# Pooling mixer carried across tiles in a streaming trunk layer: a re-timed order of the same work

## The chip, the cores and the metric

The kernel runs on all 8 cores of one Trainium2 chip, each core on its own part of the input and with no exchange between them. The metric is the device time in microseconds (us) of the slowest core. The kernel before takes 929.4 us (median of two runs, 929.09 and 929.7).

## What is computed

One layer of a hybrid trunk over 2 streams of 16384 frames with 1024 channels, and 32 short running streams of 32 frames with caches. Cut to what matters:

```python
hn   = rmsnorm(h) * g_mix
proj = hn @ w_in                       # 1024 -> 3072: hA, bA, cA, zA, vB, zB (512 each)
# mixer A (4 chunks of 128 channels)
u  = cA * hA
yA = bA * (conv3(u) + bias) * silu(zA)
# mixer B (4 groups of 128 channels, windows 2, 4, 8, 16)
pooled = trailing_mean(vB, window) - vB
yB = (pooled @ pool_w[g]) * pool_scale * silu(zB)
h = h + concat(yA, yB) @ w_out
h = h + (p @ w_ple) * sigmoid(rmsnorm(h) @ w_gate)
y = rmsnorm(h) * g_final               # also: the last 2 rows of u and 15 rows of vB as states
```

## The kernel before

A core has 8 prompt tiles of 512 frames (i = 0 to 7; NPS is 8) and one sample tile of 128 frames (i = 8); a tile has sub-tiles of 128 frames (four, and one in the sample tile). A program in Python writes out each engine's instructions in the order in which S.op is called, and adds semaphore waits for the data that an instruction reads or overwrites. Nothing is reordered afterwards: each engine works through its own list, and an instruction that waits holds up all behind it on that engine. So the place at which a step is written in the program is the subject here.

The loop over a tile has eight stages, `order`: A0, B0, A1, B1, A2, B2, A3, B3 (index gi). Stage A runs `mixer_A`: four projection chunks (L430, 8 matmuls of 512 columns each), a copy of UP (L457), the product (L460), SiLU (L464), the convolution (L467 on ScalarE, L469 and L472 on VectorE), the product with the last chunk (L476) and POOL's product into yT (L479). Stage B runs `mixer_B_front`: two chunks, a copy of VP (L508), SiLU (L511), then a chain of adds, doubling the window each time (L517, L523, L529, L534; on VectorE for groups 0 and 1, on POOL for groups 2 and 3), the pooled difference into tB (`s_pooled`, L540) and a copy of the history (`s_hist`). `mixer_B_back` of that group comes one stage later: it finishes the chain, issues the pooling matmul (L576, into one of four FB banks of PSUM) and writes the group's part of yT (L579). For group 3 it comes at the end of the tile, ahead of stage A0 of the next.

Between the mixers of tile i the outputs of tile i-1 are written, sub-tile by sub-tile: `emit_O_wout` in stages 0 to 3 (output projection L645, which reads all of yT; residual add L660 and a norm), `emit_O_tr2` in stages 2 to 5 (transposes of hn, copied by VectorE into hn2T), `emit_O_gate` in stages 3 to 6 (gate matmuls L681, tanh L688, embedding matmuls L694, product L700), and `emit_O_fin` after it: POOL's add (L720), ScalarE's Square (L724), VectorE and POOL for the inverse root (L728, L732), the scaling (L736), and the store. In the same stages the next tile is normed and transposed (`emit_N_norm`, `emit_N_tr`: Square L407, L409 on VectorE, the power L411 on POOL, scaling L413, transposes L420, copy L425 into hnT); sub-tile 0 in stages 0 and 1, sub-tiles 1 to 3 from stage 4 to stage 7.

Steps of a chain (`add_chain`) are not written at once. The first one is, and each later one when `tick()` is called: after every projection chunk, every L645 and L681 group and every pooling matmul. Each tick writes the next step of every open chain. `finish` writes the rest of a chain.

The frames lie in 9 slots (`xh`, NXB). A load into a slot is issued by `try_loads` as soon as the store from that slot has been issued; both are on SP's queue, and the load waits there for the store to be complete. All weights pass through four staging buffers (the last slot, th, and both halves of yT1): loaded there, then scaled or cast into place. For w_in that is `emit_win_group` (L351), two of three on VectorE and one on POOL. Loads that share the semaphore "misc" are waited for together: whoever needs one waits for all of them, gfin and icnt among them.

Of the kernel before, what the change touches and what calls it, by code (L numbers as in the profile page):

```python
# [122 lines left out]
def build(NPS):  # L123
# [35 lines left out]
    with es:  # L159
# [3 lines left out]
        def psum(name, shape, dt):  # L163
# [48 lines left out]
        sems = {e: es.enter_context(nc.semaphore("s_" + e)) for e in Sched.ENGS}  # L212
        dma_names = ([f"ldx{i}" for i in range(NXB)] + [f"ldp{i}" for i in range(NPB)]
                     + [f"sty{i}" for i in range(NXB)] + [f"stg{i}" for i in range(4)]
                     + ["misc", "halo", "statep", "states", "cache"])
        dma_sems = {n: es.enter_context(nc.semaphore("d_" + n)) for n in dma_names}
        S.total_wait.add("misc")
        S.total_wait.add("cache")
# [85 lines left out]
                ldstate["next"] += 1  # L304

        try_loads(limit=4)
        S.op("sp", lambda e: e.dma_start(out=gfin[:], in_=gfin_in), writes=["gfin"], dma="misc")
        S.op("sp", lambda e: e.dma_start(out=icnt[:], in_=icnt_in), writes=["icnt"], dma="misc")
        emit_pload(0)
        emit_pload(1)  # L310
# [32 lines left out]
        def emit_win_group(gidx):  # L343
            if gidx >= len(chunk_groups):
                return
            for cc in chunk_groups[gidx]:
                eng = "dve" if win_ctr[0] % 3 != 2 else "pool"
                win_ctr[0] += 1

                def consume(v, keys, cc=cc, eng=eng):  # L350
                    S.op(eng, lambda e: e.tensor_tensor(out=winb[:, :, cc * 128:(cc + 1) * 128], in0=v, in1=gmix_b,  # L351
                                                        op=ALU.mult),
                         reads=keys + ["prm"], writes=[("winb", cc)])
                stage(w_in[cc].rearrange("p (k n) -> p k n", k=8), (8, 128), consume)
# [138 lines left out]
        def mixer_B_front(g, tile):  # L493
# [58 lines left out]
            for a_ in range(0, len(adds), 2):  # L552
                grp = adds[a_:a_ + 2]
                stages.append(lambda grp=grp: [f_() for f_ in grp])
            stages.append(s_pooled)
            def s_hist():
                if tile["kind"] == "p":
# [149 lines left out]
        def emit_O_fin(i, j):  # L707
# [42 lines left out]
                s3()  # L750
                s4()

            return add_chain([s00, s0, s12, s34])

        emit_halo_front()
        emit_N_norm(0, 0)
# [7 lines left out]
        emit_win_group(0)  # L764
        emit_win_group(1)
        emit_poolw_stage()
        try_loads(limit=8)

        order = [("A", 0), ("B", 0), ("A", 1), ("B", 1), ("A", 2), ("B", 2), ("A", 3), ("B", 3)]
        for i in range(NT):  # L770
            tile = tile_desc(i)
            if i == NPS:
                emit_cache_loads()
            pendB = None
            for gi, (kind, c) in enumerate(order):
                deferred = []
                if i == 0:
                    emit_win_group(gi + 2)
                    if kind == "A":
                        emit_halo_A(c)  # L780
                    else:
                        emit_halo_B(c)
                if kind == "A":
                    mixer_A(c, tile)
                else:
                    par = mixer_B_front(c, tile)
                if pendB is not None:
                    mixer_B_back(pendB[0], tile, pendB[1])
                    pendB = None
                if kind == "B":  # L790
                    pendB = (c, par)
                if i == 0:
                    for k in {2: (0, 1, 2, 3), 3: (4, 5, 6, 7)}.get(gi, ()):
                        emit_wout_stage(k)
                    for k in {4: (0, 1, 2, 3), 5: (4, 5, 6, 7)}.get(gi, ()):
                        emit_wgate_stage(k)
                    if gi == 6:
                        emit_wple_stage(0)
                        emit_wple_stage(1)
                    if gi == 7:  # L800
                        try_loads()
                if i >= 1:
                    ns = nsub(i - 1)
                    if 0 <= gi - 3 < ns:
                        emit_O_gate(i - 1, gi - 3)
                        deferred.append((i - 1, gi - 3))
                    if 0 <= gi - 2 < ns:
                        emit_O_tr2(i - 1, gi - 2)
                    if gi < ns:
                        emit_O_wout(i - 1, gi)  # L810
                if i + 1 < NT:
                    nn = nsub(i + 1)
                    for (jn, g_norm, g_tr) in ((0, 0, 1), (1, 4, 5), (2, 5, 6), (3, 6, 7)):
                        if jn < nn:
                            if gi == g_tr:
                                emit_N_tr(i + 1, jn)
                    for (jn, g_norm, g_tr) in ((0, 0, 1), (1, 4, 5), (2, 5, 6), (3, 6, 7)):
                        if jn < nn:
                            if gi == g_norm:
                                emit_N_norm(i + 1, jn)  # L820
                for (di, dj) in deferred:
                    emit_O_fin(di, dj)
            mixer_B_back(pendB[0], tile, pendB[1])
        last = NT - 1
        for j in range(nsub(last)):
            emit_O_wout(last, j)
            emit_O_tr2(last, j)
            emit_O_gate(last, j)
            emit_O_fin(last, j)
        while chains:  # L830
            tick()

# [112 lines left out]
```

How the kernel before makes its waits and increments, by code:

```python
    def emit(self, eng, engine, sems, dma_sems):  # L94
        known = {}
        for rec in self.ops[eng]:
            waits = {}
            for (de, di) in rec["keep"]:
                drec = self.ops[de][di]
                if drec["dma"] is not None:
                    key = ("dma", drec["dma"])
                    val = drec["dma_val"]
                    if drec["dma"] in self.total_wait:
                        val = self.dma_count[drec["dma"]]
                else:
                    key = ("eng", de)
                    val = drec["sig_val"]
                if val > waits.get(key, 0):
                    waits[key] = val
            for key, val in waits.items():
                if known.get(key, 0) >= val:
                    continue
                known[key] = val
                sem = dma_sems[key[1]] if key[0] == "dma" else sems[key[1]]
                engine.wait_ge(sem, val)
            ins = rec["fn"](engine)
            if rec["dma"] is not None:
                ins.then_inc(dma_sems[rec["dma"]], 16)
            elif rec["signal"]:
                ins.then_inc(sems[eng], 1)
# [732 lines left out]
            @block.sync  # L853
            def _(e):
                S.emit("sp", e, sems, dma_sems)
                for n, v in final_waits:
                    e.wait_ge(dma_sems[n], v)
```

## Time and profile before

| what | value |
|---|---|
| median of two runs | 929.4 us |
| the profiled execution's own time | 928.4 us |
| its span on the slowest core (core 1) | 925.9 us |
| spans of the 8 cores | 921.6 to 925.9 us |
| mean granted TensorE clock of the cores | 0.900 to 0.905 |
| TensorE busy | 710.3 us (77%) |
| VectorE, ScalarE, POOL busy | 377.6, 345.0, 274.8 us |

The profiled execution is one execution, taken on the slowest core. A row of the timeline gives the start and length in us, the engine, the line, the operation, out<-in, the count, and in brackets the idle time of the engine before it with what released it. PE is TensorE, DVE VectorE, ACT ScalarE, POOL GpSimd, SPq the DMA queue of SyncE. L576 is line 576 of the kernel before. The granted clock is a share of 2.4 GHz; the engine runs at 1.2 or 2.4 GHz, so values between 0.5 and 1 are mixtures of both.

### The profile page before, as it was taken

What the parts mean: (1) busy time and instruction counts of PE and PEld (TensorE: products, weight loads), DVE (VectorE), ACT (ScalarE), POOL (GpSimd) and SP (SyncE); (2) the same over time, 40 slices, a digit from 0 to 9 for tenths busy, and PEclk for the clock granted to TensorE, in tenths of its full rate; (3) what the DMA queues carried; (4) which work ended last, traced back from release to release, by engine and by line L of the source; (5) the groups of instructions that cost most, each with busy time, mean ns of one, the idle gap of its engine ahead of it and who ended that gap; (6) DMA issues with size and microseconds to landing.
All of it is one profiled execution on the core that took longest, in us unless ns stands there. A gap on an engine that the chain in (4) does not pass through costs nothing.

```text
span 925.9 us, 11406 instructions; the slowest of 8 cores (921.6 to 925.9 us)
## 1 busy us (share of the span) xinstructions
PE 710.3 (77%) x3650; PEld 331.0 (36%) x3650; DVE 377.6 (41%) x636; ACT 345.0 (37%) x574; POOL 274.8 (30%) x301
## 2 busy tenths in 40 slices
PE   0437468998699769986997699888997799768643
PEld 0213133443344324432443244333443344334321
DVE  0235423544354425443454434533544354424421
ACT  4114462443254424442444343443443253313411
POOL 0231142144313432244125412442143313511421
PEclk9968788999899879997998899988999899969977
DMA  7366840012101210021002120211012100130110
GB/s 222 120 236 225 266 154 12 1 46 92 69 1 46 91 63 7 34 75 68 31 5 87 46 69 1 83 54 69 1 55 82 58 12 24 47 42 9 48 47 23
DMA packets 31098, 62.92 MB, mean 68 GB/s; under 512 B 12336, under 2 KB 17072, under 8 KB 31040
## 3 DMA queue, kind: packets, MB, share of 16 engines
q1 hardware_dynamic: 31040, 62.21, 20.4%
q8 instruction: 29, 0.48, 0.2%
q14 instruction: 29, 0.24, 0.1%
HBM read 44.72 MB, written 17.48 MB: 67 GB/s over the span
## 4 chain that ended last, share of the span: by engine, by line
PE 58%; POOL 12%; issue 10%; DVE 7%; DMA 7%; ACT 5%; SPq 1%; DVEq 0%; ACTq 0%; POOLq 0%
PE FB L430 30%; PE TB L645 12%; PE TB L681 9%; PE TR L420 3%; DVE th L700 3%; POOL sB L523 3%; POOL xh L720 2%; POOL sA L517 2%; POOL sA L529 2%; ACT th L688 2%; PE TB L694 2%; DMA yT<-w_in 1%; DMA th<-w_in 1%; POOL stat L411 1%; POOL sB L534 1%
## 5 line engine op out<-in xcount | busy, mean ns | idle before, releaser
L430 PE MATMUL FB<-hnT,winb 128*128 128x512 bf16 (+1 forms) x1728 | 391.7, 387 | 33.0 <-DVE UP L594 17.0
L430 PEld LDWEIGHTS FB<-hnT,winb 128*128 128x128 bf16 x1728 | 168.7, 104 | 229.3 <-issue 83.4
L407 ACT ACTIVATE hn<-xh 128x1024 bf16<-128x1024 f32 x66 | 69.5, 1053 | 215.8 <-DVE xh L660 164.6
L645 PE MATMUL TB<-woutb,yT 128*128 128x512 bf16 x528 | 125.9, 391 | 4.2 <-DVE xh L660 1.8
L681 PE MATMUL TB<-wgb,hn2T 128*128 128x512 bf16 x528 | 123.1, 387 | 1.7 <-DVE hn2T L425 1.7
L479 POOL TENSOR_TENSOR yT<-tA 128x512 bf16<-128x512 f32 (+1 forms) x36 | 43.2, 1200 | 246.5 <-DVE tA L476 162.2
L420 PE MATMUL TR<-idb,hn 128*128 128x128 bf16 (+1 forms) x536 | 46.6, 238 | 88.5 <-ACT hn L413 46.7
L720 POOL TENSOR_TENSOR xh<-xh,th 128x1024 f32<-128x1024 f32 x33 | 77.4, 2347 | 103.2 <-DVE th L700 103.2
L411 POOL TENSOR_TENSOR stat<-stat,nh 128x1 f32<-128x1 f32 (+1 forms) x67 | 37.6, 560 | 175.4 <-DVE stat L409 171.2
L413 ACT ACTIVATE hn<-xh,stat 128x1024 bf16<-128x1024 f32 x66 | 74.6, 1141 | 33.7 <-POOL stat L411 33.7
L645 PEld LDWEIGHTS TB<-woutb,yT 128*128 128x128 bf16 x528 | 51.8, 100 | 67.8 <-issue 13.9
L681 PEld LDWEIGHTS TB<-wgb,hn2T 128*128 128x128 bf16 x528 | 52.2, 99 | 66.1 <-issue 7.3
L420 PEld LDWEIGHTS TR<-idb,hn 128*128 128x128 bf16 (+1 forms) x536 | 38.0, 106 | 104.5 <-issue 95.4
L700 DVE SCALAR_TENSOR_TENSOR th<-th,TB 128x512 f32<-128x512 f32 x66 | 42.4, 683 | 60.1 <-PE TB L694 40.9
L688 ACT ACTIVATE th<-TB 128x512 f32<-128x512 f32 x66 | 35.8, 594 | 75.7 <-PE TB L681 75.7
L457 ACT ACTIVATE UP<-FB 128x512 f32<-128x512 f32 (+1 forms) x36 | 19.9, 553 | 111.2 <-PE FB L430 71.5
L576 PE MATMUL FB<-tB,pwb 128*128 128x512 bf16 (+1 forms) x36 | 15.0, 416 | 58.3 <-DVE tB L540 42.7
L724 ACT ACTIVATE th<-xh 128x1024 f32<-128x1024 f32 x33 | 34.6, 1049 | 64.8 <-POOL xh L720 64.8
L460 DVE TENSOR_TENSOR UP<-FB,UP 128x512 f32<-128x512 f32 (+1 forms) x36 | 23.3, 648 | 71.0 <-PE FB L430 57.5
L694 PE MATMUL TB<-wpb,pT 128*128 128x512 bf16 x132 | 39.2, 378 | 15.7 <-ACT th L688 15.7
L736 DVE SCALAR_TENSOR_TENSOR xh<-xh,stat,gfin_sb 128x1024 f32<-128x1024 f32 x33 | 47.2, 1431 | 8.3 <-POOL stat L732 8.2
L660 DVE TENSOR_TENSOR xh<-TB,xh 128x512 f32<-128x512 f32 x66 | 45.3, 686 | 3.4
(64 smaller groups left out, 535.6 us busy)
## 6 DMA issues: line engine op xcount, KB each, us to landing
xh<-xp SPq DMA_DIRECT2D x32, 512.0 KB, 3.5
yp<-xh SPq DMA_DIRECT2D x32, 512.0 KB, 2.7
yT<-w_in SPq DMA_DIRECT2D x11, 512.0 KB, 6.8
pin<-pp SPq DMA_DIRECT2D x32, 128.0 KB, 3.3
xh<-w_in SPq DMA_DIRECT2D x7, 512.0 KB, 5.2
th<-w_in SPq DMA_DIRECT2D x6, 512.0 KB, 6.2
yT<-w_out SPq DMA_DIRECT2D x4, 512.0 KB, 6.5
yT<-w_gate SPq DMA_DIRECT2D x4, 512.0 KB, 5.1
```

The costliest lines, as they stand in the source:

```text
L407: lambda: S.op("act", lambda e: e.activation(out=hn[h][0:ntok, :], in_=x_ap, func=AF.Square, accum_out=ss), reads=xkeys, writes=[("st", c) ...
L411: S.op("pool", lambda e: e.tensor_tensor(out=ss, in0=ss, in1=nh[0:ntok, :], op=ALU.pow), reads=[("st", c), "nh"], writes=[("st", c)])),
L413: lambda: S.op("act", lambda e: e.activation(out=hn[h][0:ntok, :], in_=x_ap, func=AF.Copy, scale=ss), reads=xkeys + [("st", c)], writes=[( ...
L420: S.op("pe", lambda e, k=k: e.transpose(out=TR[:, k * 128:k * 128 + ntok], in_=src_tile[0:ntok, k * 128:(k + 1) * 128], identity=idb[0:nto ...
L430: S.op("pe", lambda e, k=k: e.matmul(FB[b][:, 0:n], lhsT=winb[:, k, c * 128:(c + 1) * 128], rhs=src_ap[:, k, :], start=(k == 0), stop=(k = ...
L645: S.op("pe", lambda e, k=k, hf=hf, b=b: e.matmul(TB[b][:, :], lhsT=yT[par][:, k, j * 128:(j + 1) * 128], rhs=woutb[:, k, hf * 512:(hf + 1) ...
L681: S.op("pe", lambda e, k=k, hf=hf, b=b: e.matmul(TB[b][:, :], lhsT=hn2T[q][:, k, :], rhs=wgb[:, k, hf * 512:(hf + 1) * 512], start=(k == 0 ...
L688: S.op("act", lambda e, hf=hf, b=b: e.activation(out=th[tq][:, hf * 512:(hf + 1) * 512], in_=TB[b][:, :], func=AF.Tanh, scale=0.5), reads= ...
L694: S.op("pe", lambda e, k=k, hf=hf, b=b: e.matmul(TB[b][:, :], lhsT=pT[pslot][:, k, :], rhs=wpb[:, k, hf * 512:(hf + 1) * 512], start=(k == ...
L700: S.op("dve", lambda e, hf=hf, b=b: e.scalar_tensor_tensor(out=th[tq][:, hf * 512:(hf + 1) * 512], in0=th[tq][:, hf * 512:(hf + 1) * 512], ...
L720: S.op("pool", lambda e: e.tensor_tensor(out=x_ap, in0=x_ap, in1=th[0][:], op=ALU.add), reads=xkeys + [("th", 0, 0), ("th", 0, 1)], writes ...
L736: S.op("dve", lambda e: e.scalar_tensor_tensor(out=x_ap, in0=x_ap, scalar=ss, in1=gfin[:], op0=ALU.mult, op1=ALU.mult), reads=xkeys + [("s ...
```

## The change

The change writes steps at other places; all arithmetic stays. Lines of the kernel after are one lower than those of before up to about L550, and one higher behind (L540 is L539 there, L576 is L577, L736 is L737). Its parts:

- `pendB` is no longer emptied at a tile's end: the back of group 3 is written after stage A0 of the next tile. The loop gets one more turn (i = NT) that has no tile, which writes the last back and the outputs of the sample tile, in place of a block of its own. Ahead of the cache loads of the sample tile all open chains are written out.
- POOL's add chains get an empty step ahead of `s_pooled`, and `emit_O_fin` gets one between POOL's add and ScalarE's Square.
- All w_in steps are on VectorE. gfin has a semaphore of its own and is loaded in stage 6 of tile 0. Of the four x loads ahead of tile 0 one stays, and three follow in stage 2.

```diff
-        S.op("sp", lambda e: e.dma_start(out=gfin[:], in_=gfin_in), writes=["gfin"], dma="misc")
...
-                eng = "dve" if win_ctr[0] % 3 != 2 else "pool"
+                eng = "dve"
...
+            if aeng == "pool":
+                stages.append(lambda: None)
             stages.append(s_pooled)
...
-            return add_chain([s00, s0, s12, s34])
+            return add_chain([s00, lambda: None, s0, s12, s34])
...
-        try_loads(limit=8)
+        try_loads(limit=5)
...
-        for i in range(NT):
-            tile = tile_desc(i)
+        pendB = None
+        for i in range(NT + 1):
+            tile = tile_desc(i) if i < NT else None
             if i == NPS:
+                while chains:
+                    tick()
                 emit_cache_loads()
-            pendB = None
...
                 if pendB is not None:
-                    mixer_B_back(pendB[0], tile, pendB[1])
+                    mixer_B_back(pendB[0], pendB[2], pendB[1])
                     pendB = None
-                if kind == "B":
-                    pendB = (c, par)
+                if tile is not None and kind == "B":
+                    pendB = (c, par, tile)
...
+                    if gi == 2:
+                        try_loads(limit=8)
                     if gi == 6:
                         emit_wple_stage(0)
                         emit_wple_stage(1)
+                        S.op("sp", lambda e: e.dma_start(out=gfin[:], in_=gfin_in), writes=["gfin"], dma="gfin")
...
-            mixer_B_back(pendB[0], tile, pendB[1])
-        last = NT - 1
-        for j in range(nsub(last)):
-            emit_O_wout(last, j)
-            emit_O_tr2(last, j)
-            emit_O_gate(last, j)
-            emit_O_fin(last, j)
+                if tile is None:
+                    tick()
```

What stands where, before and after, at three places of a steady tile.

TensorE at the border of two tiles, before: the last two chunks of B3, the transposes of hn for the next tile, the pooling matmul of group 3, A0 of the next tile, and the first output projection.

```order
L430 MATMUL FB<-hnT,winb 128x512 x16
L420 MATMUL TR<-idb,hn 128x128 x8
L576 MATMUL FB<-tB_0,pwb 128x512
L430 MATMUL FB<-hnT,winb 128x512 x32
L645 MATMUL TB<-woutb,yT 128x512 x16
```

The same place after.

```order
L429 MATMUL FB<-hnT,winb 128x512 x16
L419 MATMUL TR<-idb,hn 128x128 x8
L429 MATMUL FB<-hnT,winb 128x512 x32
L577 MATMUL FB<-tB_0,pwb 128x512
L646 MATMUL TB<-woutb,yT 128x512 x16
```

The pooling matmul has changed places with the 32 matmuls of A0, and stands right ahead of the output projection.

VectorE at the same border, before: from the last hnT copy to the residual adds of the first output projection.

```order
L425 COPY hnT<-TR 128x8x128
L540 SCALAR_TENSOR_TENSOR tB_0<-sB,VP 128x512
L736 SCALAR_TENSOR_TENSOR xh<-xh,stat,gfin_sb 128x1024
L579 SCALAR_TENSOR_TENSOR yT<-FB,prm_sb,tB_0 128x512
L460 TENSOR_TENSOR UP<-FB,UP 128x512
L469 SCALAR_TENSOR_TENSOR tA_0<-UP,prm_sb,tA_0 128x512
L472 SCALAR_TENSOR_TENSOR tA_0<-UP,prm_sb,tA_0 128x512
L476 TENSOR_TENSOR tA_0<-FB,tA_0 128x512
```

The same place after.

```order
L424 COPY hnT<-TR 128x8x128
L729 TENSOR_SCALAR stat<-stat 128x1
L737 SCALAR_TENSOR_TENSOR xh<-xh,stat,gfin_sb 128x1024
L459 TENSOR_TENSOR UP<-FB,UP 128x512
L539 SCALAR_TENSOR_TENSOR tB_0<-sB,VP 128x512
L468 SCALAR_TENSOR_TENSOR tA_0<-UP,prm_sb,tA_0 128x512
L471 SCALAR_TENSOR_TENSOR tA_0<-UP,prm_sb,tA_0 128x512
L475 TENSOR_TENSOR tA_0<-FB,tA_0 128x512
L580 SCALAR_TENSOR_TENSOR yT<-FB,prm_sb,tB_0 128x512
```

L540 has moved behind L736 and L460, and the write of yT (L579) from ahead of A0's vector work to behind all of it.

VectorE from stage A2 to stage B2, before: the norm sums (stat), A2's vector work, the product of the gate (L700, th), the copy hn2T, and the scaling of two finished sub-tiles (L736).

```order
L728 TENSOR_SCALAR stat<-stat 128x1
L460 TENSOR_TENSOR UP<-FB,UP 128x512
L736 SCALAR_TENSOR_TENSOR xh<-xh,stat,gfin_sb 128x1024
L469 SCALAR_TENSOR_TENSOR tA_0<-UP,prm_sb,tA_0 128x512
L472 SCALAR_TENSOR_TENSOR tA_0<-UP,prm_sb,tA_0 128x512
...
L736 SCALAR_TENSOR_TENSOR xh<-xh,stat,gfin_sb 128x1024
L540 SCALAR_TENSOR_TENSOR tB_0<-sA,VP 128x512
L700 SCALAR_TENSOR_TENSOR th<-th,TB 128x512 x2
L425 COPY hn2T<-TR 128x1024
L425 COPY hnT<-TR 128x8x128
```

The same place after.

```order
L459 TENSOR_TENSOR UP<-FB,UP 128x512
L729 TENSOR_SCALAR stat<-stat 128x1
L468 SCALAR_TENSOR_TENSOR tA_0<-UP,prm_sb,tA_0 128x512
L471 SCALAR_TENSOR_TENSOR tA_0<-UP,prm_sb,tA_0 128x512
L737 SCALAR_TENSOR_TENSOR xh<-xh,stat,gfin_sb 128x1024
...
L737 SCALAR_TENSOR_TENSOR xh<-xh,stat,gfin_sb 128x1024
L701 SCALAR_TENSOR_TENSOR th<-th,TB 128x512 x2
L424 COPY hn2T<-TR 128x1024
L424 COPY hnT<-TR 128x8x128
L539 SCALAR_TENSOR_TENSOR tB_0<-sA,VP 128x512
```

L736 of stage A2 has moved behind L469 and L472, and L540 of stage B2 behind both copies. On ScalarE the Square L724 has moved behind the next copy (L457 or L508) and the scaling L413, at each of the four sub-tiles of a tile.

## Rows read from the trace of the kernel before

**Rows 1.** The page: the chain by engine (its share of the span), and one group of instructions.

```profile
PE 58%; POOL 12%; issue 10%; DVE 7%; DMA 7%; ACT 5%; SPq 1%; DVEq 0%; ACTq 0%; POOLq 0%
...
L724 ACT ACTIVATE th<-xh 128x1024 f32<-128x1024 f32 x33 | 34.6, 1049 | 64.8 <-POOL xh L720 64.8
```

**Rows 2.** Windows: start:end, length, busy of PE, PEld, DVE, ACT, POOL; clock, DMA.

```profile
152.55:733.00 580.45, 499.58 (x2474) 230.26 (x2473) 256.23 (x427) 232.30 (x386) 188.91 (x210) 0.93 0.14 49
...
239.00:248.24 9.24, 9.17 (x34) 3.71 (x34) 2.55 (x4) 2.06 (x4) 1.12 (x1) 0.77 0.45 158
```

**Rows 3.** Waits of PE, 163.84 to 744.21: us in total, times, longest.

```profile
PE FB L576 <- DVE tB L540: 26.3, 6, 4.8
PE TR L420 <- DVE hn2T L425: 22.2, 6, 3.7
PE TR L420 <- ACT hn L413: 17.5, 6, 2.9
```

**Rows 4.** Timeline of PE in tile 1.

```profile
213.28 1.01 PE L420 MATMUL TR<-idb,hn 128*128 128x128 bf16 x8 [3.71 <-DVE hn2T L425]
...
234.05 0.61 PE L420 MATMUL TR<-idb,hn 128*128 128x128 bf16 x8 [2.92 <-ACT hn L413]
...
239.07 0.58 PE L576 MATMUL FB<-tB,pwb 128*128 128x512 bf16 x1 [4.41 <-DVE tB L540]
...
239.45 8.95 PE L430 MATMUL FB<-hnT,winb 128*128 128x512 bf16 x32
```

**Rows 5.** Timeline of DVE beside A0 of tile 2.

```profile
240.04 0.75 DVE L579 SCALAR_TENSOR_TENSOR yT<-FB,prm_sb,tB 128x512 bf16<-128x512 f32 x1
...
249.88 0.69 DVE L476 TENSOR_TENSOR tA<-FB,tA 128x512 f32<-128x512 f32 x1
```

**Rows 6.** Timeline of tile 1, stages A2 and B2.

```profile
193.50 1.27 DVE L736 SCALAR_TENSOR_TENSOR xh<-xh,stat,gfin_sb 128x1024 f32<-128x1024 f32 x1
...
194.85 0.34 SPq L741 DMA_DIRECT2D yp<-xh  x1
...
195.97 0.75 DVE L472 SCALAR_TENSOR_TENSOR tA<-UP,prm_sb,tA 128x512 f32<-128x512 f32 x1
...
197.58 0.33 SPq L285 DMA_DIRECT2D xh<-xp  x1
...
200.89 1.06 ACT L407 ACTIVATE hn<-xh 128x1024 bf16<-128x1024 f32 x1 [1.06 <-DMA xh<-xp]
...
206.40 1.98 DVE L736 SCALAR_TENSOR_TENSOR xh<-xh,stat,gfin_sb 128x1024 f32<-128x1024 f32 x1 [0.81 <-POOL stat L732]
...
207.58 1.09 ACT L688 ACTIVATE th<-TB 128x512 f32<-128x512 f32 x2 [0.23 <-PE TB L681]
```

**Rows 7.** Timeline: a Square in tile 1; a store and its load in tile 2.

```profile
214.41 1.06 ACT L407 ACTIVATE hn<-xh 128x1024 bf16<-128x1024 f32 x1 [5.74 <-DMA xh<-xp]
...
304.15 0.34 SPq L741 DMA_DIRECT2D yp<-xh  x1
...
308.76 0.33 SPq L285 DMA_DIRECT2D xh<-xp  x1
```

**Rows 8.** The page's rate in 40 slices; timeline of the head.

```profile
GB/s 222 120 236 225 266 154 12 1 46 92 69 1 46 91 63 7 34 75 68 31 5 87 46 69 1 83 54 69 1 55 82 58 12 24 47 42 9 48 47 23
...
15.77 0.35 PE L420 MATMUL TR<-idb,hn 16*128 16x16 bf16 x8 [15.77 <-DMA icnt_sb<-icnt]
...
53.32 1.23 DVE L351 TENSOR_TENSOR winb<-yT,prm_sb 128x1024 bf16<-128x1024 f32 x1 [14.34 <-DMA yT<-w_in]
...
59.09 3.48 PE L430 MATMUL FB<-hnT,winb 128*128 128x512 bf16 x8 [11.44 <-DVE UP L594]
```

**Rows 9.** Timeline of PE at the end of tile 0.

```profile
143.28 0.59 PE L576 MATMUL FB<-tB,pwb 128*128 128x512 bf16 x1 [6.08 <-DVE tB L547]
```

**Rows 10.** Timeline of the sample tile, stage A3.

```profile
876.68 1.06 ACT L724 ACTIVATE th<-xh 128x1024 f32<-128x1024 f32 x1 [5.86 <-POOL xh L720]
...
878.14 0.26 PE L576 MATMUL FB<-tB,pwb 128*128 128x128 bf16 x1 [4.62 <-ACT UP L457]
```

More of the change, by code:

```diff
@@ L214, in build @@
                      + [f"sty{i}" for i in range(NXB)] + [f"stg{i}" for i in range(4)]
-                     + ["misc", "halo", "statep", "states", "cache"])
+                     + ["misc", "halo", "statep", "states", "cache", "gfin"])
         dma_sems = {n: es.enter_context(nc.semaphore("d_" + n)) for n in dma_names}
@@ L782, in build @@
                         emit_halo_B(c)
[L783 to L786, printed above, removed]
+                if tile is not None:
+                    if kind == "A":
+                        mixer_A(c, tile)
+                    else:
+                        par = mixer_B_front(c, tile)
                 if pendB is not None:
-                    mixer_B_back(pendB[0], tile, pendB[1])
+                    mixer_B_back(pendB[0], pendB[2], pendB[1])
                     pendB = None
-                if kind == "B":
-                    pendB = (c, par)
+                if tile is not None and kind == "B":
+                    pendB = (c, par, tile)
                 if i == 0:
```

## Prediction

> **What bounds the kernel now.** I read the page's chain first, then TensorE's waits, then the timeline of one tile, row by row. In the chain TensorE has 58% of the span, POOL 12%, ScalarE and VectorE little each [rows 1]: no engine is full, and the stages differ. The head ends at 152.55, with the first output projection; six tiles follow until 733. There TensorE is busy for 499.6 us of 580.45, 96.7 a tile, at a mean granted clock of 0.93 [rows 2]. Its waits over six tiles name three places [rows 3]: the pooling matmul L576 for tB (26.3 us, 6 times), transposes for the copy hn2T (22.2) and transposes for hn (17.5). That is 66 us, 11 a tile. Tile 1 (152.55 to 248.24, 95.7 us) shows them in order [rows 4]: 3.71 before 213.28 (stage B2), 2.92 before 234.05 (B3), 4.41 before L576 at 239.07. After the last two the clock is at 0.77 of full speed [rows 2], between its two levels, and the 32 matmuls of A0 take 8.95 us [rows 4]; at full clock they would take 0.77 x 8.95 = 6.9. So a tile has 11 us of waits and at least 2 of low clock: 13 us is about the most that another order can win in it.
>
> **What the change does per tile.** Times are tile 1's, lines those of before.
> *L576 of B3 goes behind A0.* Its 4.41 wait ends, and A0 can start as soon as hnT is there. But L645 of sub-tile 0 reads all of yT and comes right behind. The last part of yT is written by L579, which on VectorE now stands behind L469, L472 and L476 of A0. In before A0 started at 239.45, and L476 of that A0 ran from 249.88 to 250.57; with L579's 0.75 and a handover of 0.4 [rows 4, 5] yT is ready 11.9 after A0's start. L645 now waits for that; in before it started 8.8 after A0, at 248.24. So a new wait of 2.7 (3.1 less the pooling matmul) stands before L645, and all of TensorE's work is queued behind it. Of the 4.41, 1.3 are left, and more if A0 starts earlier.
> *L540 one tick later.* At B2 VectorE waited in L540 for POOL, with both L700 and the hn2T copy behind it; that made the 3.71. VectorE is free of it now, and what is late next decides.
> *L724 one tick later.* ScalarE no longer stands in L724 waiting for POOL's L720 (64.8 us in all [rows 1]) with L508 behind it. But L736, the last step of a finished sub-tile, comes later too. At A2 it ran at 193.50, ahead of L472. Now it follows L472, which ended at 196.72 [rows 6] and is itself 0.7 later, since L724 (1.05 [rows 1], less some idle time before it) runs ahead of L464 and L467. So L736 starts at 197.4, 3.9 later. The store follows L736 by 1.35 us, the load into the freed slot follows the store by 2.73, and that tile's Square L407 follows the load by 3.3 (194.85, 197.58, 200.89 [rows 6]). L407 thus starts at 204.8 instead of 200.89, and L508, L413, L724, L511 and L688 queue behind it on ScalarE. By their durations L688 starts at 209.5 instead of 207.58, and L736, after L728 and POOL's L732, runs from 210.2 to 211.5 or 212.2; before it ended at 208.4. Both L700 and the copy follow, and the transposes come at 213.9 instead of 213.28. **The 3.71 wait is not won: +0.6.**
> Both lengths of L736 are rows: 1.27 at 193.50, and 1.98 at 206.40 beside POOL's adds [rows 6]. It will stand beside L529 now; I take the middle, and the ends are 0.35 a tile to either side.
> The Trainium skill (SBUF — State Buffer, "SBUF: two separate sides") says that a VectorE instruction with two SBUF inputs and a GpSimd one exclude each other for the whole instruction. The trace agrees, with 1.98 beside 1.27. By that page L736 would have its long form in all six tiles, 2 us more in the sum.
> *The ring goes on.* L736 is now 3.5 later for the next sub-tile, so the next L407, which began at 214.41 when its load landed [rows 7], begins at 217.9. At A3 its followers on ScalarE (L457, L413 behind POOL's power, L724, L464, L467: 5.5 us) and VectorE (L469, L472: 1.7) put L736 at 225.1, its store at 226.4, the load at 229.2, the third L407 at 232.4. By the spacing of the same instructions in tile 1, L413 starts 2.2 later, and the transposes 1.4 after that: 236.0 instead of 234.05. A0 follows by 1.6, at 237.6 instead of 239.45, and L645 is at 237.6 + 11.9 = 249.5 instead of 248.24. **Each steady tile is 1.2 us longer: +7 over six.** Two of the three waits become waits for loads (some 5 us before 236 the longest), and one moves before L645; the clock stays low in A0. Bounds for a tile: -1 (A0 at full clock, L736 short) to +3.3 (low clock again in L645, rival 3).
>
> **Head.** gfin (0.52 MB) leaves the queue ahead of the first transposes, which wait until 15.77 for a load behind it. At the first slice's 222 GB/s it is worth 2.4 us at most [rows 8]; I take 2. Three x loads (1.57 MB) leave the place ahead of the w_in loads for which VectorE waits, and TensorE behind it 11.44 us before 59.09. At the third slice's 236 GB/s [rows 8] they are 6.7 us. They come back among the later weight loads, for which VectorE and ScalarE wait as well: I count back 4.7. The head gains 4; bounds +3 (all comes back, and a wait more) and -9. The eight winb steps that go from POOL to VectorE cost nothing while VectorE waits for those loads anyway (14.34 before 53.32 [rows 8]); without that cover they cost 8 x 1.23 = 10.
> At tile 0's end there is no ring yet: L576 waits 6.08 [rows 9]. A0 can start at about 138 instead of 143.7, and L645 11.9 (low clock) or 9.9 later, 148 to 150 instead of 152.55. I take -4 (-2.5 to -4.5).
>
> **End.** Ahead of the sample tile, UP waits for the cache loads. L736 no longer runs behind L540, so these loads start 4 us earlier. But L645 of tile 7's first sub-tile, which ran in that wait, now follows L576, which needs a PSUM bank that UP frees. Both come to about 834 for the second L645: 0 (-1 to +2). In the sample tile nothing is loaded, so there is no ring: L457 no longer stands behind L724, which waited 5.86 for POOL (876.68), and most of the 4.62 before 878.14 goes [rows 10]. POOL's adds at B3 start before L732. I take -5 (-3 to -7). The tail from the loop instead of a block of its own issues the same instructions: 0.
>
> **Sum.** -4 - 4 + 7 + 0 - 5 = -6. The profiled execution took 928.4 (span 925.9), so 922.4. The median of the runs lies 1.0 above it, at 929.4: 923 for a median.
>
> **Rivals.**
> 1. *The loads hide, and the waits are won.* If the x loads land before ScalarE reaches L407, L413 at B3 comes 1.15 earlier (L724 is no longer ahead of it), A0 starts at 234.4 and at full clock, and L645 at 234.4 + 9.9 = 244.3, 3.9 earlier. B2's copy, freed from L540, comes 2.4 earlier and spares 1.5 of low clock. That is 7.8 a tile: 929.4 - 47 - 13 = 869; with half of the tile's gain, about 893. For it: L540 and L724 are the waits that rows 1 and 3 name. Against it: L407 at 200.89 and 214.41 starts only when its load lands, already now.
> 2. *Slower: the ring stretches.* It has three store-to-load links in a row. One link in tile 2 took 4.6 instead of 2.7 (304.15, 308.76 [rows 7]). If stores take that long at all three, a tile has 5.7 more: 929.4 - 6 + 34 = 957. It decides from 4 us a tile on. Against it: the links of tile 1 are all near 2.7.
> 3. *The clock falls again in L645.* Its new wait of 2.7 stands right behind a slow A0. A0 lost 2.05 at 0.77; the same in L645, six times, gives 923 + 12 = 935. Against it: after 2.92 of waiting at 234.05 the eight transposes took 0.61, as they do elsewhere, where after 3.71 they took 1.01 [rows 4] (in two of the six tiles 1.01 here too, so I don't drop it). The Trainium skill (TensorE: Matmul & The Clock Gate, "What's actually happening") has half clock as the default, which activity lifts; the row at 0.77 agrees.
>
> **How the numbers follow.** My sum 0.58, rival 1 in whole or half 0.22, rival 2 0.08, rival 3 0.12. Two per cent (about what a measurement of this kernel can tell from no change) is 19 us: faster holds rival 1, slower holds rival 2, the rest is within. The bounds of the sum, taken together, give 906 to 941 for the likeliest case. Without the far part of rival 1 and without rival 2 the range is 901 to 941.
>
> **What would show it.** In the profile after: no wait at L576 of B3; 2 to 3 us of waiting at the first L645 of each tile for yT; L407 for x loads 3 to 6 us later; the hn2T wait still there, or part of it moved before L694 (ScalarE th). If L407 waits for no load, rival 1 holds; if loads are released over 4 us after their stores, rival 2; if the first L645 takes 5 us or more, rival 3. I am wrong if a steady tile differs from 97.9 by more than 3, or if the first L645 does not start at 145 +- 5.

## The result, and the profile after

The kernel after took 951.7 us (median of 11 runs, 944.6 to 1003.1), the kernel before 943.0 beside it (10 runs, 928.5 to 971.0): a ratio of 1.018, 95% interval 1.010 to 1.025. On a second chip (run e11 below) it was 938.9 against 932.2, ratio 1.006 (1.003 to 1.010). With 2% as the least that counts as a change, the first comparison leaves open whether the kernel after is slower, and in the second the two are the same; it is faster in neither. The forecast was 923, which is 6 below the 929.4 of before, and the first median lies outside its range. Of the 22 us between 929.4 and 951.7 the kernel before has 14 in that comparison too.

In the first comparison each run of the kernel after had at least one core at a mean granted clock of 0.885 or less, on the second chip 9 runs of 11 had none, so single cores are read below. Spans and clocks of the profiled execution:

```profile
core 0: 926.7 us, clock 0.908
core 1: 925.3 us, clock 0.910
core 2: 952.2 us, clock 0.878
core 3: 951.9 us, clock 0.876
core 4: 924.7 us, clock 0.913
core 5: 920.0 us, clock 0.913
core 6: 942.6 us, clock 0.881
core 7: 940.5 us, clock 0.888
```

Four cores have 920 to 927, about what the cores of before have (921.6 to 925.9). Cores 2, 3, 6 and 7 took 16 to 29 longer than the same cores of before. Windows of core 6, then of core 2 (start:end, length, busy of PE, PEld, DVE, ACT, POOL; clock, DMA):

```profile
255.00:305.00 50.00, 48.78 (x214) 21.17 (x213) 20.60 (x35) 16.57 (x28) 9.94 (x12) 0.81 0.06 22
```
```profile
255.00:305.00 50.00, 45.88 (x235) 21.53 (x238) 22.30 (x39) 22.34 (x37) 13.28 (x17) 1.00 0.07 22
```

In the same stretch core 6 is granted 0.81 and core 2 1.00. Core 6 is busier there, so this isn't the fall behind a pause that the prediction spoke of; its 16 matmuls take 4.37 where core 5 takes 3.62 for the same ones:

```profile
305.97 4.37 PE L682 MATMUL TB<-wgb,hn2T 128*128 128x512 bf16 x16
```
```profile
310.57 3.62 PE L682 MATMUL TB<-wgb,hn2T 128*128 128x512 bf16 x16
```

Windows of 5 us on core 6 between 255 and 305 show 0.81 as well. So this value is a level of its own, and no mixture of 1.2 and 2.4 GHz, as values between 0.5 and 1 were said to be above. From 555 to 605 the two have changed places (0.81 on core 2, 1.00 on core 6). The Trainium skill (TensorE: Matmul & The Clock Gate, "Seeing it yourself") has a peak-current limit that takes a whole die to 13/16 of the clock; 0.81 is 13/16. The trace agrees on the level, not on the extent: in this execution pairs of cores were held, not dies.

What the order itself does is read from cores 0, 1, 4 and 5, which had none of it, each against the same core of before: in before the cores reach the first output projection between 148.5 and 152.6, and the 152.55 of [rows 2, 4] is the latest of them. Core 5 before, then after; the six tiles, and the end from the first output projection of tile 7 on:

```profile
149.06:729.65 580.59, 499.75 (x2474) 230.25 (x2473) 256.06 (x427) 232.49 (x386) 188.88 (x210) 0.93 0.14 49
729.65:922.70 193.05, 138.88 (x783) 67.97 (x781) 72.80 (x136) 58.12 (x111) 50.62 (x50) 0.88 0.12 31
```
```profile
139.50:733.43 593.93, 504.87 (x2472) 231.80 (x2473) 258.63 (x426) 231.62 (x384) 183.14 (x211) 0.93 0.14 48
733.43:920.00 186.57, 134.30 (x782) 65.88 (x782) 74.50 (x133) 58.79 (x110) 49.08 (x50) 0.89 0.12 31
```

The first output projection starts at 139.50 instead of 149.06: -9.6. The six tiles take 593.9 instead of 580.6: +13.3, or 2.2 each. The end takes 186.6 instead of 193.1: -6.5. The sum is -2.7. On the four cores the spans change by +4.4, -0.6, +3.1 and -2.7, on average +1.1: head -7.5, six tiles +14.6, end -6.0.

Tile 1 of core 5 shows the steps. TensorE, as in [rows 4]:

```profile
197.26 0.81 PE L695 MATMUL TB<-wpb,pT 128*128 128x512 bf16 x3 [2.45 <-ACT th L689]
...
201.12 1.01 PE L419 MATMUL TR<-idb,hn 128*128 128x128 bf16 x8 [2.61 <-DVE hn2T L424]
201.93 9.44 PE L429 MATMUL FB<-hnT,winb 128*128 128x512 bf16 x32
...
224.79 1.01 PE L419 MATMUL TR<-idb,hn 128*128 128x128 bf16 x8 [4.36 <-ACT hn L412]
226.82 8.93 PE L429 MATMUL FB<-hnT,winb 128*128 128x512 bf16 x32 [1.01 <-DVE stat L729]
235.59 0.38 PE L577 MATMUL FB<-tB,pwb 128*128 128x512 bf16 x1
238.75 3.61 PE L646 MATMUL TB<-woutb,yT 128*128 128x512 bf16 x16 [2.78 <-DVE yT L580]
```

The pooling matmul L577 waits no more. At B2 (197 to 201) there are two waits, 2.45 for the tanh and 2.61 for hn2T, in place of one of 3.71; at B3 4.36 in place of 2.92; and the new one of 2.78 ahead of the output projection. The cause of the first three stands on ScalarE, on SP's queue and on VectorE:

```profile
191.71 1.06 ACT L406 ACTIVATE hn<-xh 128x1024 bf16<-128x1024 f32 x1 [4.94 <-DMA xh<-xp]
...
195.01 1.04 ACT L725 ACTIVATE th<-xh 128x1024 f32<-128x1024 f32 x1
...
196.53 1.07 ACT L689 ACTIVATE th<-TB 128x512 f32<-128x512 f32 x2
...
221.15 1.06 ACT L406 ACTIVATE hn<-xh 128x1024 bf16<-128x1024 f32 x1 [5.08 <-DMA xh<-xp]
```
```profile
185.69 0.34 SPq L742 DMA_DIRECT2D yp<-xh  x1
188.42 0.33 SPq L285 DMA_DIRECT2D xh<-xp  x1
199.26 0.34 SPq L742 DMA_DIRECT2D yp<-xh  x1
201.97 0.33 SPq L285 DMA_DIRECT2D xh<-xp  x1
```
```profile
197.21 1.97 DVE L737 SCALAR_TENSOR_TENSOR xh<-xh,stat,gfin_sb 128x1024 f32<-128x1024 f32 x1 [0.81 <-POOL stat L733]
199.11 1.27 DVE L701 SCALAR_TENSOR_TENSOR th<-th,TB 128x512 f32<-128x512 f32 x2
200.30 0.68 DVE L424 COPY hn2T<-TR 128x1024 bf16<-128x1024 bf16 x1
```

The store waits for L737, the load follows it by 2.7 as in [rows 6], the Square L406 waits for the load, and L725 and L689 stand in ScalarE's queue behind it: that is the 2.45. L737 follows L725 through the norm, and L701 and the copy hn2T stand behind it on VectorE: that is the 2.61. The Square at 221.15 waits 5.08 for the third load of the tile, and the 4.36 at B3 follows from it.

### The profile page after: what moved, and what is told of

Same layout as the page of the kernel before. It is cut to its first block, busy times and chain, and to the rows that moved or that the text cites. A ratio compares the mean times of both kernels' runs of the same rounds, so it can differ in the third digit from the quotient of the medians.

```text
span 952.2 us, 11295 instructions; the slowest of 8 cores (920.0 to 952.2 us)
## 1 busy us (share of the span) xinstructions
PE 729.0 (77%) x3580; PEld 336.6 (35%) x3650; DVE 392.4 (41%) x644; ACT 345.7 (36%) x574; POOL 254.6 (27%) x293
## 4 chain that ended last, share of the span: by engine, by line
PE 61%; DMA 11%; DVE 9%; issue 8%; ACT 7%; POOL 2%; SPq 1%; DVEq 0%; ACTq 0%; POOLq 0%
PE FB L429 31%; PE TB L646 14%; PE TB L682 10%; PE TR L419 4%; DMA xh<-xp 3%; DMA yT<-w_in 3%; DMA yp<-xh 2%; DVE th L701 2%; ACT hn L412 2%; ACT th L689 2%; PE TB L695 2%; DVE xh L737 1%; DVE winb L350 1%; DMA icnt_sb<-icnt 1%; ACT tA L466 1%
## 5 line engine op out<-in xcount | busy, mean ns | idle before, releaser
L429 PE MATMUL FB<-hnT,winb 128*128 128x512 bf16 (+1 forms) x1699 | 397.3, 393 | 38.7 <-ACT t16h L592 15.7
L406 ACT ACTIVATE hn<-xh 128x1024 bf16<-128x1024 f32 x66 | 69.6, 1054 | 320.4 <-DVE xh L661 202.7
L646 PE MATMUL TB<-woutb,yT 128*128 128x512 bf16 x505 | 131.9, 414 | 38.1 <-DVE yT L580 19.6
L419 PE MATMUL TR<-idb,hn 128*128 128x128 bf16 (+1 forms) x536 | 49.1, 246 | 90.3 <-ACT hn L412 57.7
L412 ACT ACTIVATE hn<-xh,stat 128x1024 bf16<-128x1024 f32 x66 | 75.0, 1147 | 49.5 <-POOL stat L410 45.5
L646 PEld LDWEIGHTS TB<-woutb,yT 128*128 128x128 bf16 x528 | 53.7, 105 | 96.1 <-issue 59.2
L419 PEld LDWEIGHTS TR<-idb,hn 128*128 128x128 bf16 (+1 forms) x536 | 40.0, 110 | 107.0 <-issue 99.6
L408 DVE TENSOR_SCALAR stat<-stat 128x1 f32<-128x1 f32 (+1 forms) x67 | 10.2, 153 | 132.1 <-ACT hn L406 127.8
L689 ACT ACTIVATE th<-TB 128x512 f32<-128x512 f32 x66 | 35.7, 593 | 68.8 <-PE TB L682 68.7
L701 DVE SCALAR_TENSOR_TENSOR th<-th,TB 128x512 f32<-128x512 f32 x66 | 42.3, 682 | 40.8 <-PE TB L695 26.0
L737 DVE SCALAR_TENSOR_TENSOR xh<-xh,stat,gfin_sb 128x1024 f32<-128x1024 f32 x33 | 52.1, 1578 | 13.9 <-POOL stat L733 13.9
L468 DVE SCALAR_TENSOR_TENSOR tA<-UP,prm_sb,tA 128x512 f32<-128x512 f32 (+1 forms) x36 | 25.5, 707 | 53.8 <-ACT tA L466 53.8
L424 DVE COPY pT<-TR 128x256 bf16<-128x256 bf16 x33 | 9.6, 292 | 87.4 <-PE TR L419 86.3
```

Source lines behind the costliest of these rows:

```text
L406: lambda: S.op("act", lambda e: e.activation(out=hn[h][0:ntok, :], in_=x_ap, func=AF.Square, accum_out=ss), reads=xkeys, writes=[("st", c) ...
L412: lambda: S.op("act", lambda e: e.activation(out=hn[h][0:ntok, :], in_=x_ap, func=AF.Copy, scale=ss), reads=xkeys + [("st", c)], writes=[( ...
L419: S.op("pe", lambda e, k=k: e.transpose(out=TR[:, k * 128:k * 128 + ntok], in_=src_tile[0:ntok, k * 128:(k + 1) * 128], identity=idb[0:nto ...
L429: S.op("pe", lambda e, k=k: e.matmul(FB[b][:, 0:n], lhsT=winb[:, k, c * 128:(c + 1) * 128], rhs=src_ap[:, k, :], start=(k == 0), stop=(k = ...
L646: S.op("pe", lambda e, k=k, hf=hf, b=b: e.matmul(TB[b][:, :], lhsT=yT[par][:, k, j * 128:(j + 1) * 128], rhs=woutb[:, k, hf * 512:(hf + 1) ...
L689: S.op("act", lambda e, hf=hf, b=b: e.activation(out=th[tq][:, hf * 512:(hf + 1) * 512], in_=TB[b][:, :], func=AF.Tanh, scale=0.5), reads= ...
```

## The experiments

The change has four parts that can be made alone: the carry of group 3's back, the empty step ahead of the Square L725 ("late Square"), the empty step ahead of the pooled difference of groups 2 and 3 ("late pooled difference"), and the head. Ratios are to the kernel before, run beside each, on four chips, so differences between experiments are taken from the ratios or from runs on one chip. The ratios of e1, e2, e4 and e7 lie within 2% of 1; these are read by their traces.

**e1, the carry alone** (the loop with `pendB` and the turn i = NT, put into before).

> Only the carry of group 3's back across tiles (and the turn of the loop without a tile). Theory (the parts as costed in the prediction, on cores whose clock is not disturbed): the wait at the pooling matmul of B3 goes, A0 starts right behind the transposes at about 234.7 instead of 239.45, yT is ready 11.9 later at 246.6 instead of 248.24: -1.6 a tile, -10 in all, and -4 at the border of tiles 0 and 1; about 915 on a core at a clock of 0.90 or more. Rival A (the wait only changes place, with the transposes later as well): 0 a tile, 925. Rival B (the carry, by giving TensorE a denser run of matmuls over the tile's border, is what brings pairs of neighbouring cores to a lower clock): at least one pair at 0.89 or lower in every run, while the kernel before on the same chip has runs with none.

945.2 us, ratio 1.015 (1.013 to 1.017): 14 us longer. The waits went as the theory says; the time did not. Two cores with the same waits, core 1 and core 2, tile 2 of each:

```profile
250.89:349.81 98.92, 86.02 (x412) 38.80 (x413) 42.69 (x71) 38.60 (x64) 31.91 (x36) 0.91 0.14 49
```
```profile
247.89:343.03 95.14, 82.09 (x413) 37.99 (x414) 43.65 (x71) 38.48 (x64) 31.75 (x36) 0.96 0.15 51
```

Core 1 is granted 0.91 and takes 98.9, core 2 0.96 and 95.1. The output projections at the start of these tiles:

```profile
250.89 5.08 PE L645 MATMUL TB<-woutb,yT 128*128 128x512 bf16 x16 [2.78 <-DVE yT L579]
```
```profile
247.89 3.61 PE L645 MATMUL TB<-woutb,yT 128*128 128x512 bf16 x16 [2.78 <-DVE yT L579]
```

Behind the same 2.78 one takes 5.08 and the other 3.61; A3 and A0 are longer on core 1 as well (9.47 and 9.86 instead of 8.11 and 8.75). This is rival 3 of the prediction, on core 1 in every tile, on core 2 in one, in 35 of the 48 tiles in all; no core came back from it within the six tiles. Cores end between 923 and 944, and the slowest is the metric. Rival B falls: three of the four runs had no core below 0.89.

**e2, the late Square alone.**

```diff
-            return add_chain([s00, s0, s12, s34])
+            return add_chain([s00, lambda: None, s0, s12, s34])
```

> Only the empty step between POOL's add and ScalarE's Square of a finished sub-tile. Theory (the ring): each store, x load and Square of the next tile comes 3 to 4 us later, Squares wait for loads of 4 us landing time, and a steady tile gets up to 2.5 us longer: +15 in the six tiles, -4 at the end: 936 on an undisturbed core. Rival A (the wait at B3's pooling matmul absorbs the later transposes): 0 a tile, 922. Rival B (ScalarE is freed from waiting for POOL and the step gains): -3 a tile, 905. Pairs of cores at a lower clock: as many as the kernel before shows on the same chip.

927.2 us, ratio 0.996 (0.994 to 0.998). Core 7, tile 2 and the end:

```profile
254.79:353.59 98.80, 84.08 (x413) 38.66 (x412) 42.52 (x72) 38.63 (x65) 30.12 (x35) 0.91 0.14 49
750.07:925.80 175.73, 132.99 (x783) 66.52 (x781) 72.00 (x136) 58.88 (x111) 48.91 (x50) 0.92 0.16 35
```

The tile is 2.1 longer than the 96.7 of before, as expected; the end is 17 shorter, not 4. The step costs where loads follow it and gains where none do.

**e3, the late pooled difference alone.**

```diff
+            if aeng == "pool":
+                stages.append(lambda: None)
             stages.append(s_pooled)
```

> Only the empty step ahead of the pooled difference of groups 2 and 3. Theory: at B2 VectorE no longer stands behind POOL's adds, the copy of hn2T comes 2.4 earlier, and the wait of 3.7 there falls by 2; the wait at B3's pooling matmul stays: -1 to -2 a tile, about 917 on an undisturbed core. Rival A: VectorE then waits later in the same stage, 0 a tile, 925. Pairs of cores at a lower clock: as many as the kernel before shows on the same chip.

903.5 us, ratio 0.971 (0.969 to 0.974): more than was expected. Core 3, tile 2, and stage A3 of tile 1:

```profile
245.53:338.00 92.47, 80.85 (x413) 37.25 (x412) 43.07 (x72) 38.39 (x65) 31.94 (x35) 0.96 0.15 52
```
```profile
211.75 0.61 PE L420 MATMUL TR<-idb,hn 128*128 128x128 bf16 x8 [1.55 <-DVE hn2T L425]
...
212.20 7.07 PE L430 MATMUL FB<-hnT,winb 128*128 128x512 bf16 x32
```

The hn2T wait falls from 3.71 to 1.55, and the 32 matmuls behind it take 7.07; behind 3.71 they took 7.99 and 9.62 in tiles 1 and 2 of before. Wait and clock together make a tile 4.3 shorter, where 1 to 2 were expected. On core 3 the end does not move (192.6); six of the cores have 189.1 to 189.7 there.

**e4, the head alone.**

> Only the head: gfin late and with a semaphore of its own, three x loads behind stage A1 of tile 0, all w_in steps on VectorE. Theory: the first output projection 4 to 5 us earlier than 152.55, nothing else: 921 on an undisturbed core. Rival A (the bytes all come back among the later weight loads): 0, 925. Rival B (all of the 9 us by which the kernel after reaches the first output projection earlier comes from here, and none from the carry): 917. Pairs of cores at a lower clock: as many as the kernel before shows on the same chip.

925.9 us, ratio 0.995 (0.993 to 0.997): -5, as the theory says.

**e5, the kernel after without the late Square.**

```diff
-            return add_chain([s00, lambda: None, s0, s12, s34])
+            return add_chain([s00, s0, s12, s34])
```

> The kernel after without the empty step between POOL's add and the Square L725. Theory: that step is what lengthens the ring of store, load and Square (alone it made a tile 98.7 to 99.1 instead of 96.7) and it takes back what the later pooled difference of B2 wins (alone 92.3 a tile): tiles of 91 to 93 here, the end 10 longer than in the kernel after, about 895. Rival A: the carry is what takes the gain back (its new wait for yT ahead of the first output projection): tiles of 95 to 99 and about 925. Rival B: it lies in the pair carry and late pooled difference only where the clock is low in the first output projection: tiles of 92 on some cores and 95 on others, about 910.

897.6 us, ratio 0.964 (0.962 to 0.967). One empty step is the difference between 939 to 952 and 898. The carry's 2.8 ahead of the output projection is still there (17.0 us in six tiles on the slowest core, core 4), and a tile there has 91.9 to 94.4.

**e6, late pooled difference and head.**

> Late pooled difference and the new head, no carry and no empty step ahead of the Square. Theory: the two add up, 903 - 5 = 898. Rival (the head's bytes come back once the tiles are shorter): 903.

898.3 us, ratio 0.965 (0.962 to 0.968). The two add up, and the carry (e5 has it, e6 doesn't) is worth nothing here.

**e7, the kernel after without the carry.**

> The kernel after without the carry: late pooled difference, late Square, new head. Theory: the late Square keeps its own price in the six tiles (+2.3 each) and its own gain at the end (-17), but destroys the gain of the late pooled difference, since the copy of hn2T comes late again: tiles near 98, 920. Rival A: the parts add up, 27 + 4 + 5 less than 930: 894. If this is near 894 and the kernel after near 927 on undisturbed cores, the carry alone loses 30.

923.4 us, ratio 0.992 (0.989 to 0.994). Beside e6 on the same chip the late Square alone makes the difference of 25 us: the gain of the late pooled difference is gone as soon as it stands beside it. Stage B2, core 6:

```profile
207.97 0.81 PE L695 MATMUL TB<-wpb,pT 128*128 128x512 bf16 x3 [2.99 <-ACT th L689]
...
211.84 1.01 PE L419 MATMUL TR<-idb,hn 128*128 128x128 bf16 x8 [2.61 <-DVE hn2T L424]
212.64 9.28 PE L429 MATMUL FB<-hnT,winb 128*128 128x512 bf16 x31
```

The same rows as in the kernel after: 2.99 and 2.61, and 9.28 for A3.

**e9 and e12, the x loads.** Is the late Square's price paid in load waits, or in the order on the engines? e9 is the kernel after, e12 is e5, each without the x loads into used slots:

```diff
+            if q >= NXB and i < NPS:
+                return
             S.op("sp", lambda e: e.dma_start(out=xh[:, slot, :], in_=xsrc), writes=[("xh", slot)], dma=f"ldx{slot}")
```

> The kernel after without the loads of prompt frames into a slot that has been used before (31 minus 8 of the x loads and their waits are left out, from the second sub-tile of tile 2 on): the Square L406 of the next tile then waits only for L737 of the sub-tile that had the slot, not for store and load. The empty step ahead of the Square L725 stays. Theory (the price of that step is paid over the ring: L737, store, load, Square, tanh L689, copy of hn2T): from tile 2 on L689 is no longer late, the hn2T wait falls from 2.6-3.2 to about 1.5, A3 takes 7.1 instead of 9.4, tiles of 92 or less instead of 99, about 885. Rival (the price is the order on VectorE and ScalarE itself, L737 behind the convolution and L725 behind the scaling): tiles stay at 97 to 99, about 925.

> The kernel without the empty step ahead of the Square L725 (897.6, tiles of 92 to 93), and also without the loads of prompt frames into slots used before (left out, with their waits, from the second sub-tile of tile 2 on). With the empty step, leaving these loads out made a tile 95.6 instead of 99. Theory (3.4 of the empty step's price are load waits, the rest is the order on ScalarE and VectorE: L725 behind the scaling L412, so L737 late ahead of the product L701): without the step the loads are hidden but for the wait of the last Square, tiles of 91 to 92.5, at most 1 shorter than with loads. Rival (loads cost 3.4 a tile whatever the order, and the step costs the same 6 to 7 on its own): tiles of 89, about 875.

910.8 us, ratio 0.976 (0.970 to 0.982), and 894.3, ratio 0.966 (0.960 to 0.972). In e9 most tiles have 95.6 instead of 99, in e12 92.2, as with loads. The expectation of e9 that A3 would be fast held only in part; stage B2 on VectorE, then TensorE:

```profile
489.22 1.97 DVE L739 SCALAR_TENSOR_TENSOR xh<-xh,stat,gfin_sb 128x1024 f32<-128x1024 f32 x1 [0.81 <-POOL stat L735]
491.12 1.27 DVE L703 SCALAR_TENSOR_TENSOR th<-th,TB 128x512 f32<-128x512 f32 x2
```
```profile
493.14 0.74 PE L421 MATMUL TR<-idb,hn 128*128 128x128 bf16 x8 [2.29 <-DVE hn2T L426]
493.67 8.66 PE L431 MATMUL FB<-hnT,winb 128*128 128x512 bf16 x32
```

(L739, L703 and L421 are L737, L701 and L419 there.) The scaling still ends later than the gate matmuls need: its Square stands behind the scaling L412 on ScalarE, and the product L703 stands behind it on VectorE with no gap. That leaves 2.29 instead of 1.55, and a slow A3. But not every tile of e9 has 95.6: on cores 1 and 7 the first three have 92.5 to 92.8. Two tiles of core 1, and the output projection with which each of them begins:

```profile
237.62:330.38 92.76, 82.30 (x413) 37.69 (x414) 43.04 (x71) 38.81 (x64) 30.46 (x36) 0.96 0.08 29
612.38:707.95 95.57, 85.11 (x413) 38.38 (x414) 43.00 (x71) 38.81 (x64) 30.44 (x36) 0.93 0.09 31
```
```profile
237.62 3.61 PE L648 MATMUL TB<-woutb,yT 128*128 128x512 bf16 x16 [2.78 <-DVE yT L582]
...
612.38 5.16 PE L648 MATMUL TB<-woutb,yT 128*128 128x512 bf16 x16 [2.78 <-DVE yT L582]
```

Both tiles have the same waits (2.28, 1.90, 2.78); the first has A0 at 8.67 and L648 at 3.61, the second 9.95 and 5.16. That is the whole 2.8 between them. The order is the same in both, so this is the clock of rival 3 again. Without loads the late Square thus costs less than 1 a tile where these two blocks stay fast (92.5 to 92.8 beside 92.2), and 3.4 where they do not. In the kernel after L646, the same matmuls, has 3.61 in 22 of the 24 tiles of the four cores above, and a tile has 99 all the same. So of the 7 us between 99 and 92 the loads hold 3.4 by most tiles of e9, and about 6 by those where L648 is as fast.

**e8 and e10, the back of group 3 inside A0.** The carry of e5, but A0 is handed `pendB`, and writes the pooled difference behind its first chunk and the matmul behind its second; e10 has the late Square for the last outputs only:

```diff
             bh = proj_chunk(c, src, skeys, n)
...
+            if back is not None:
+                finish(back[1][1])
             bc = proj_chunk(8 + c, src, skeys, n)
...
+            if back is not None:
+                mixer_B_back(back[0], back[2], back[1])
             bz = proj_chunk(12 + c, src, skeys, n)
...
-            return add_chain([s00, s0, s12, s34])
+            return add_chain([s00] + [lambda: None] * (i >= NPS - 1) + [s0, s12, s34])
```

> As the first of these four, but the back of group 3 is written inside A0 of the next tile: its pooled difference behind A0's first chunk, its matmul behind the second, its write of yT ahead of A0's convolution. That takes away what the first output projection waits for (yT behind A0's vector work) without bringing back the wait at B3's end. Theory: the new wait of 2.8 goes, the first output projection follows A0 without a gap, a tile has 87 to 89, and the time is 865 to 880. Rival (the pooled difference then waits for POOL's adds and holds up VectorE and the matmul behind A0's second chunk): a wait of 2 to 3 at the pooling matmul, tiles of 91, about 890.

> The kernel with group 3's back inside A0 (872.9, no empty step ahead of the Square), with that empty step only for the outputs of tile 7 and of the sample tile, where no x load follows. Theory: the tiles stay at 89, and the end (193 without the step, 175.7 with it where there was no carry, 185.9 with both) gets 7 to 17 shorter: 856 to 866. Rival (the end's gain came only from the block behind the last tile, which the carry has turned into a turn of the loop): 872.

872.9 us, ratio 0.938 (0.935 to 0.940), as its theory says, and 866.5, ratio 0.928 (0.923 to 0.934), at the upper edge of its theory: the fastest version here. The border of tiles 2 and 3 in e8, core 4:

```profile
321.55 0.38 PE L581 MATMUL FB<-tB,pwb 128*128 128x512 bf16 x1
321.77 3.62 PE L429 MATMUL FB<-hnT,winb 128*128 128x512 bf16 x16
325.22 3.62 PE L650 MATMUL TB<-woutb,yT 128*128 128x512 bf16 x16
```

Neither the pooling matmul nor the output projection waits. A tile of this core has 88.5 to 91.0.

**e11, the kernel after once more, on another chip.**

> The kernel after, unchanged, on this chip. Theory (its order costs nothing more than 925 to 930 on undisturbed cores; the pairs of cores at a clock of 0.88 that made 952 belong to the chip or the moment): 926 to 932, no pair under 0.89 in most runs, as with the kernel without the carry (923). Rival (the carry together with the empty step brings pairs of cores to a lower clock): 944 to 960 again with at least one pair at 0.89 or less in each run, while the kernel before on the same chip has none.

938.9 us, ratio 1.006 (1.003 to 1.010). Neither holds as written: the clocks are mostly undisturbed, but it is 7 above the theory. In the nine runs with every core above 0.89 the mean core has 928.5 (before: 926.0, ten runs) and the slowest 935.8 (before: 929.3). The slower cores have some tiles of 100 to 103; core 5 ahead of such a tile's end and behind it:

```profile
528.08 1.01 PE L419 MATMUL TR<-idb,hn 128*128 128x128 bf16 x8 [5.86 <-ACT hn L412]
...
542.65 4.96 PE L646 MATMUL TB<-woutb,yT 128*128 128x512 bf16 x16 [2.78 <-DVE yT L580]
```

A wait of 5.86 behind a late load and a low clock in L646 (4.96): the ring and rival 3, now and then, on one core or another. In the profiled execution L646 took more than 4.5 in 6 of 48 tiles.

## Why the prediction was wrong

Two steps failed: the term of the tiles, +7, which is half of what they cost, and the step from the sum of one core to the slowest of eight.

- **The wait at L576 goes, a new one of 2.7 stands ahead of the output projection.** Right: 2.78 in each tile.
- **The 3.71 at B2 is not won: +0.6, and the ring goes on.** Right in mechanism, and the point on which the whole result hangs. The rows are the ones named: store and load 2.7 apart, L406 waiting for the load, L689 late; the transposes come 0.9 later in the tile than before (61.6 instead of 60.7 from its start). e3 and e7 show the two halves of that step: the late pooled difference alone is worth 27 us, and the late Square takes it back.
- **A steady tile +1.2, +7 over six.** This is the term of the sum that failed by its size: +14.6 over six on the four cores without the 0.81 (13.3 to 16.6), 2.4 a tile. The sum took the order's delay at B2 and gave A3's clock no term, neither there nor where it could be won. On core 5 the 32 matmuls of A3 took 9.25 on average over the six tiles, 8.67 before, which is 0.6 of the 1.0 a tile by which the term fell short there; the rest is longer waiting. Rival 1 had both for B2 (2.4 of wait, 1.5 of clock; e3: 4.3 together) and was yet dismissed, with 0.22 in whole or half: the ring that speaks against it reached TensorE only with the late Square (in e3 the wait for hn at B3 is the 2.92 of before). The parts were never summed each by itself, where that would have come out.
- **Head -8.** The sum of head and border was -8, measured -7.5 on average (-4.9 to -9.6); e4 shows 5 of it in the time.
- **End -5.** Measured -6.0 on average. The sum hides two terms: the late Square alone gains 17 there (e2), and with the carry only 6 of it is left (e8 to e10: 6.4). Why the carry costs 11 there was not tried.
- **The sum of -6.** It did not come out even where the clock was undisturbed: +1.1 on average, by the term of the tiles. That core 5 ends at 920.0, near the forecast, is luck: its head is the earliest of the eight, and against its own 922.7 of before it gained 2.7.
- **From one core to the metric.** The prediction worked on one core of a kernel whose cores lay within 4 us, and put the spread of the cores at nothing. In the new order cores spread over 13 us (e11) to 21 us (e1), and the slowest of eight is what counts: on the second chip the mean core lost 2.5 and the slowest 6.5. Rival 3 is part of it (5.08 or 3.61 behind the same wait in e1), late loads are another (e11). It was priced for all tiles and cores alike and given 0.12; in the kernel after it came in 2 of the 24 tiles of the four cores and in 6 of 48 in e11, so that its 935 is near the second chip's 938.9 is luck too.
- **The first median.** 14 of the 29 us between it and the forecast lie in the base: the kernel before had 943.0 in that comparison, with six runs of ten at 942 or more, and what its cores were granted there is not on record. For the kernel after the profile shows cores at 0.81, which no step of the prediction had. That the order causes them is not shown, and e11 speaks against it. Why the cores of the first chip had it stays open.
- **Rival 2** (store to load 4.6 instead of 2.7) did not come: 2.7 in both links shown.
- **The range.** Added end to end, the bounds given reach 902 to 949, not 906 to 941; 951.7 lies outside of these too.

## What to carry to other kernels

Cost the parts of a re-timing one by one, and then in pairs, before adding them: here an empty step worth -27 us, another worth -4 and a head worth -5 made -8 together, because the second one delays the copy that the first one frees. In this kernel delaying a step by a tick was not free where something was released by it: look for the step whose end frees a slot for a store and a load, and try it ahead of the work that has time. When a wait is moved behind a block of work, look for a place inside the block: two chunks earlier, the same carry gained 25 us.

## What the runs showed of the hardware

- TensorE's granted clock can stay at 0.81 for 50 us and more on a pair of neighbouring cores, with the engine busy nearly all the time (48.78 of 50 us), while another pair is granted 1.00 in the same stretch. 16 matmuls of 512 columns then take 4.37 instead of 3.62.
- The price of a wait can be more than its length, and does not follow from the length alone. Behind waits of 1.55 the next 32 matmuls took 7.07 in every tile of e3, behind 2.29 8.48 to 8.76 in e9, behind 2.61 8.86 to 9.44 on the four cores of the kernel after, behind 3.71 7.99 to 9.65 in the kernel before. In e3 a wait shortened by 2.2 went with a tile 4.3 shorter.
- Behind the same wait of 2.78, on one core, 16 matmuls took 3.61 in some tiles and 5.16 in others (e9, core 1).
- L737 took 1.97 beside POOL's add in the kernel after too, as in [rows 6], and L741, the same step in e8, 2.05; the median of its 33 times is 1.28 on both cores shown.
